# A reordered start and a reordered state space stage in a two-layer encoder kernel

## What was changed

The first weight unit is requested right behind x, ahead of the small vectors. ScalarE rounds unit 0 ahead of the scaled copies of the transposes, and unit 1 between their halves; VectorE does the remainders in the same places. TensorE runs the first group of the norm's transposes ahead of the transposition of the small vectors, which moves to another bank. In the state space stage VectorE copies the first state and does the scores of heads 2 and 3 ahead of the reciprocal; ScalarE copies the second state ahead of its table change; TensorE makes both carried products after head 3; and the rounding and remainder of the third output weight unit move to the end of the heads.

```diff
--- before.py
+++ after.py
@@ -368,6 +368,7 @@
 
             for t in range(NT):
                 sp.dma_start(x[:, t, :], x_in_d[t * P:(t + 1) * P, :]).then_inc(S["x_in"], 16)
+            load(U_WIN, rows(e_w_in, 0, 4, WIN_GROUPS[0][1], H), 4)
 
             n = 0
             for name in ("e_norm_mix_pre", "e_norm_ffn_pre"):
@@ -387,7 +388,7 @@
             n += 40
             sp.dma_start(vrow[n:n + 8, :], a["e_conv_b"][0].rearrange("(c p) -> c p", p=P)).then_inc(S["vrow_in"], 16)
             for c, (_, col) in enumerate(WIN_GROUPS):
-                for hf in range(2):
+                for hf in range(0 if c else 1, 2):
                     load(U_WIN + 2 * c + hf, rows(e_w_in, 4 * hf, 4, col, H), 4)
             def square(w, u0, cols):
                 for c in range(cols):
@@ -732,10 +733,11 @@
             act.wait_ge(S["consts"], 1)
             roots(0, lambda t, hf: x[:, t, hf * H:(hf + 1) * H], lambda k: act.wait_ge(S["x_in"], 16 * NT),
                   lambda t, hf: vgz[:, hf, t, :])
+            round_hi(0)
             act.wait_ge(S["vcol_ready"], 1)
-            turned(0, V_GAIN["mix0"], (0,))
-            round_hi(0)
-            turned(0, V_GAIN["mix0"], (1, 2, 3))
+            turned(0, V_GAIN["mix0"], (0, 1))
+            round_hi(1)
+            turned(0, V_GAIN["mix0"], (2, 3))
             act.wait_ge(S["ident_ready"], 1)
             A(ident_all[:, :], ident[:, :], ACT.Copy)
 
@@ -783,7 +785,7 @@
                 act.wait_ge(S["dt_ready"], 2)
                 A(dts[:, 4, :, :], dts[:, 3, :, :], ACT.Ln).then_inc(S["dt_done"], 1)
 
-            nxt = [1]
+            nxt = [2]
 
             def ahead(end, turns=None):
                 while nxt[0] < end:
@@ -862,6 +864,8 @@
                     ins = A(squ[:, t, c], B[t][:, c], ACT.Square, accum_out=nrm[:, 4 * t + h:4 * t + h + 1])
             link(ins)
             A(nrm[:, 0:8], nrm[:, 0:8], ACT.Sqrt, scale=1.0 / P, bias=epsc[:, :]).then_inc(S["root_a"], 1)
+            act.wait_ge(S["st_made"], 2)
+            A(St[1], B[4 + 3][:, :], ACT.Copy).then_inc(S["st_copied"], 1)
             A(root[:, NT:], ones[:, 0:1], ACT.Exp)
             act.wait_ge(S["inverse_a"], 1)
             for t in range(NT):
@@ -881,11 +885,6 @@
             for h in range(B_HEADS):
                 if h >= 4:
                     decays(h)
-                if h == 2:
-                    act.wait_ge(S["st_made"], 2)
-                    A(St[1], B[4 + 3][:, :], ACT.Copy).then_inc(S["st_copied"], 1)
-                if h == 3:
-                    ahead(U_WOUT0 + 3)
                 if h == 6:
 
                     turned(1, None, (0, 1))
@@ -895,6 +894,7 @@
                     for t in range(NT):
                         A(xn[:, t, H:H + 256], Y_BANKS[0][:, t * 256:(t + 1) * 256], ACT.Copy).then_inc(S["y_copied"], 1)
                 if h == 7:
+                    ahead(U_WOUT0 + 3)
                     group_squares(0)
             A(root[:, NT:], ones[:, 0:1], ACT.Sqrt)
             link(group_squares(1))
@@ -1298,7 +1298,7 @@
 
             norm(0)
             dve.wait_ge(S["vcol_t"], 1)
-            dve.tensor_copy(vcol[:, :], B[7][:, 0:V_N]).then_inc(S["vcol_ready"], 1)
+            dve.tensor_copy(vcol[:, :], B[3][:, 0:V_N]).then_inc(S["vcol_ready"], 1)
             dve.wait_ge(S["vcol_ready"], 1)
 
             raw3 = vcol[:, V_LB:V_LB + 12].rearrange("p (l h) -> p l h", l=3)
@@ -1307,9 +1307,10 @@
             for l in range(3):
                 ins = TT(lbt[:, l, :], raw3[:, l, :], lbt[:, 7, :], ALU.subtract)
             ins.then_inc(S["gates_done"], 1)
-            turned(0, V_GAIN["mix0"], (0,))
             ahead(1)
-            turned(0, V_GAIN["mix0"], (1, 2, 3))
+            turned(0, V_GAIN["mix0"], (0, 1))
+            ahead(2)
+            turned(0, V_GAIN["mix0"], (2, 3))
             def lower_bounds():
                 dve.wait_ge(S["logs_done"], 1)
                 link(TT(lbt[:, 6, :], lbt[:, 3, :], lbt[:, 4, :], ALU.add))
@@ -1535,21 +1536,19 @@
             for d in range(2):
                 TT(by_head(Xs[d]), by_head(xsn[:, d, :]), over_head(wfac[:, d, :]), ALU.mult).then_inc(S["xw_done"], 1)
 
+            dve.wait_ge(S["st_made"], 1)
+            dve.tensor_copy(St[0], B[7][:, :]).then_inc(S["st_copied"], 1)
+            scores(2)
+            scores(3)
             dve.wait_ge(S["root_a"], 1)
             dve.reciprocal(nrm[:, 0:8], nrm[:, 0:8]).then_inc(S["inverse_a"], 1)
-            for h in range(B_HEADS):
-                if h >= 2:
-                    scores(h)
-                if h == 1:
-                    dve.wait_ge(S["st_made"], 1)
-                    dve.tensor_copy(St[0], B[7][:, :]).then_inc(S["st_copied"], 1)
-                if h in (3, 4):
-
-                    t = 4 - h
+            for h in range(4, B_HEADS):
+                scores(h)
+                if h in (4, 5):
+
+                    t = 5 - h
                     dve.wait_ge(S["yo_made"], 2 - t)
                     TT(by_head(Yo[t]), by_head(B[t][:, :]), over_head(expo[:, 3 - t, :]), ALU.mult).then_inc(S["yo_scaled"], 1)
-                if h == 3:
-                    ahead(U_WOUT0 + 3)
                 if h == 6:
 
                     turned(1, None, (0, 1))
@@ -2048,9 +2048,9 @@
                                 ins = mm(o, x[:, t, cols], diags[n][:, t, :], b == 0 and t == 0, True)
                     ins.then_inc(S["turned"], 1)
 
-            def turn_norm(m, n):
-
-                turn(m, lambda: pe.wait_ge(S["diag_ready"], n + 1 if n < 4 else n), n)
+            def turn_norm(m, n, js=range(4)):
+
+                turn(m, lambda: pe.wait_ge(S["diag_ready"], n + 1 if n < 4 else n), n, js)
 
             def half_turned(m, hf):
 
@@ -2083,10 +2083,10 @@
 
 
             pe.wait_ge(S["ident_ready"], 1)
+            turn_norm(0, 0, (0,))
             pe.wait_ge(S["vrow_in"], 16 * 9)
-            pe.transpose(B[7][:, 0:V_N], vrow, ident[0:V_N, 0:V_N]).then_inc(S["vcol_t"], 1)
-            pe.wait_ge(S["vcol_ready"], 1)
-            turn_norm(0, 0)
+            pe.transpose(B[3][:, 0:V_N], vrow, ident[0:V_N, 0:V_N]).then_inc(S["vcol_t"], 1)
+            turn_norm(0, 0, (1, 2, 3))
 
             def job(j):
 
@@ -2237,10 +2237,9 @@
                 if h == 1:
                     pe.wait_ge(S["st_copied"], 1)
                     states(1)
-                if h == 2:
+                if h == 3:
                     pe.wait_ge(S["o_copied"], 2)
                     carried(0)
-                if h == 3:
                     carried(1)
 
             for hf in range(2):
```

## The program it belongs to

```python
h = rmsnorm(x, e_norm_mix_pre[j])
u = h @ e_w_in[j]
q_a, ff_a, fb_a, i_a, g_a, z_b, xbc_b, dtf_b, dtb_b = _split(u, EVEN_SPLITS)
o_a = hgrn2_mixer(q_a, ff_a, fb_a, i_a, g_a, lb_all[li], e_a_norm[j])
o_b = mamba2_mixer(z_b, xbc_b, dtf_b, dtb_b, e_conv_w[j], e_conv_b[j],
                   e_A_log[j], e_dt_bias[j], e_D[j], e_b_norm[j])
mix = jnp.concatenate([o_a, o_b], axis=-1) @ e_w_out[j]
x = x + rmsnorm(mix, e_norm_mix_post[j])

# inside mixer B, per chunk of 128 tokens and per direction (8 heads)
scores = jnp.einsum('bctgn,bcsgn->bgcts', Cc, Bc)
y_diag = jnp.einsum('bgcts,bgrcts,bcsgrp->bctgrp', scores, L, xc)
states = jnp.einsum('bcsgn,bgrcs,bcsgrp->bcgrpn', Bc, decay_states, xc)
y_off = jnp.einsum('bctgn,bcgrpn,bgrct->bctgrp', Cc, states, jnp.exp(a_cs))
```

## The kernel as it stood

| what | value |
|---|---|
| median of 3 runs | 1609.22 us (1606.08 to 1611.37) |
| profiled execution, its own time | 1606.78 us |
| profiled execution, span in the trace | 1605.0 us |
| TensorE busy | 1540.8 us (96%) |
| VectorE busy | 1289.3 us (80%) |
| ScalarE busy | 1065.7 us (66%) |
| share of TensorE in the chain that ended last | 84% |
| DMA | 445.27 MB, mean 277 GB/s |

### Its profile

One profiled execution on the slowest core, in us unless ns is written; L12 is line 12 of the kernel. 1 busy time (PEld: TensorE's weight loads), 2 busy tenths in 40 slices (PEclk: granted clock), 3 DMA queues, 4 the chain that ended last, 5 costly groups with the idle time before them and its releaser, 6 DMA issues.

```text
span 1605.0 us, 22051 instructions
## 1 busy us (share of the span) xinstructions
PE 1540.8 (96%) x8025; PEld 1304.7 (81%) x8025; DVE 1289.3 (80%) x1216; ACT 1065.7 (66%) x1032; POOL 74.1 (5%) x103
## 2 busy tenths in 40 slices
PE   7998999999899989999999999999999999999997
PEld 6986789999696668888888888888888888878876
DVE  4797575675755699899889889889889889889886
ACT  5567453344736677777777777787777777777775
POOL 3151220000000100000000000000000000000000
PEclk9998799999999999999999999999999999999999
DMA  9432276555453349999999999989999999999970
GB/s 328 154 120 79 79 205 228 184 173 189 169 184 106 113 169 354 388 369 362 376 320 357 379 376 356 375 323 358 372 376 358 374 328 359 373 354 339 387 279 27
DMA packets 201692, 445.27 MB, mean 277 GB/s; under 512 B 7183, under 2 KB 29947, under 8 KB 201643
## 3 DMA queue, kind: packets, MB, share of 16 engines
q1 hardware_dynamic: 199434, 437.34, 75.9%
q0 software_dynamic: 2208, 7.27, 1.9%
HBM read 443.51 MB, written 1.08 MB: 277 GB/s over the span
## 4 chain that ended last, share of the span: by engine, by line
PE 84%; DVE 8%; ACT 4%; issue 3%; POOL 1%; DMA 0%; SPq 0%; DVEq 0%; ACTq 0%
PE bank L1987 82%; DVE lo L1200 3%; ACT hi L683 2%; PE bank L2494 1%; ACT hT_hi L728 1%; POOL E L574 1%; DVE x L1263 0%; DVE acc L1855 0%; PE bank L2388 0%; DVE cout L1444 0%; DVE xn L1275 0%; ACT xn L705 0%; DMA xn<-in_e_conv_b 0%; DVE hT_lo L1253 0%; DVE he_lo L1779 0%
## 5 line engine op out<-in xcount | busy, mean ns | idle before, releaser
L1200 DVE TENSOR_TENSOR lo<-raw,hi 128x2048 fp32r<-128x2048 f32 x415 | 949.7, 2294 | 194.6 <-ACT hi L683 194.0
L683 ACT ACTIVATE hi<-raw 128x2048 fp32r<-128x2048 f32 x415 | 795.6, 1919 | 346.7 <-PE bank L1987 346.1
L1987 PE MATMUL bank<-hi,he_hi 128*128 128x512 f32 x896 | 354.3, 395 | 3.1 <-DVE lo L1200 1.6
L1987 PE MATMUL bank<-hi,he_lo 128*128 128x512 f32 x896 | 349.3, 390 | 0.0
L1987 PE MATMUL bank<-lo,he_hi 128*128 128x512 f32 x896 | 348.9, 389 | 0.0
L1987 PEld LDWEIGHTS bank<-hi,he_hi 128*128 128x128 f32 x896 | 168.3, 188 | 38.0 <-DVE lo L1200 3.2
L1987 PEld LDWEIGHTS bank<-hi,he_lo 128*128 128x128 f32 x896 | 168.2, 188 | 35.7
L1987 PEld LDWEIGHTS bank<-lo,he_hi 128*128 128x128 f32 x896 | 168.5, 188 | 33.5
L1987 PE MATMUL bank<-hT_hi,hi 128*128 128x256 f32 x640 | 181.9, 284 | 2.8 <-DVE hT_lo L1253 2.8
L1987 PE MATMUL bank<-hT_lo,hi 128*128 128x256 f32 x640 | 181.1, 283 | 0.0
L1987 PE MATMUL bank<-hT_hi,lo 128*128 128x256 f32 x640 | 181.1, 283 | 0.0
(11 more groups left out here) (432 smaller groups left out, 1503.9 us busy)
## 6 DMA issues: line engine op xcount, KB each, us to landing
raw<-in_o_w_exp_gate SPq DMA_DIRECT2D x112, 1024.0 KB, 5.3
raw<-in_o_w_exp_up SPq DMA_DIRECT2D x112, 1024.0 KB, 5.4
raw<-in_o_w_exp_down SPq DMA_DIRECT2D x112, 1024.0 KB, 5.2
raw<-in_e_w_in SPq DMA_DIRECT2D x16, 1024.0 KB, 10.4
raw<-in_o_w_qkv SPq DMA_DIRECT2D x12, 1024.0 KB, 5.1
raw<-in_e_w_ffn_gate SPq DMA_DIRECT2D x11, 1024.0 KB, 5.5
raw<-in_e_w_ffn_up SPq DMA_DIRECT2D x11, 1024.0 KB, 5.4
raw<-in_e_w_ffn_down SPq DMA_DIRECT2D x11, 1024.0 KB, 5.8
```

What stands on the lines that cost most here:

```text
L683: A(hi[u % SPLIT][:, :], raw[u % RAW][:, :], ACT.Copy).then_inc(S["hi_ready"], 1)
L1200: TT(lo[u % SPLIT][:, :], raw[u % RAW][:, :], hi[u % SPLIT][:, :].bitcast(F32), ALU.subtract).then_inc(S["lo_ready"], 1)
L1987: return pe.matmul(o, l, r, start=first, stop=last, skip_group_check=True)
```

## Expected

Where the change acts, one engine at a time was taken to set the pace, by dependence rather than throughput. The sum was 1609.2 - 2.2 - 2.3, about 1604.7 us, range 1600.5 to 1608.5.

## Timing with the edit

Run time stayed within half a per cent, down by 0.3%.

The changed kernel took 1604.63 us as the median of 12 runs (1601.87 to 1610.73), beside 1608.95 us for the kernel before. The ratio is 0.997, with a 95% interval of 0.9958 to 0.9983: between 2.7 and 6.8 us less. The profiled execution of the changed kernel has a span of 1604.2 us.

A forecast was written before the change was run, and what follows sets the result against it.

The forecast's parts named there:

- 2.2 us won at the start: Start, up to the first product: transposes and rounding leave the chain, less what is given back; net gain about 2.2 us.
- 2.3 us won in the state space heads: State space heads: TensorE's 3.71 us wait goes, head 3's work runs inside a remaining pause; gain about 2.3 us.
- The first size: Start: transposes and rounding off the chain, 3.9 us, less about 0.8 us for low halves behind the remainder.
- The second, an estimate for which no row was named: Start: the vector loads queue behind a unit of 1 MB, giving back about 0.9 us.
- The smaller pause: Heads: carried products still wait for ScalarE's scaled outputs, which the earlier state copy pushes back about 0.6 us.
- the way to a slower result: Heads: granted clock falls in the new pause, stays at half through the next 27 us; about 1624 us, slower 0.05.
- The moved rounding: Output unit's rounding and remainder, moved to the end of the heads: behind long output products, should cost nothing.

## Afterwards

### Why the total was right and its two terms were not

The forecast was 1604.7 us, the sum of 2.2 us won at the start and 2.3 us won in the state space heads. The kernel took 1604.63 us. The sum was right by luck, because two errors offset each other: the start gave nothing, and the heads gave about twice their term.

**Main cause.** The gain comes from the state space part, which alone measured a ratio of 0.9967 (0.9951 to 0.9983), 5.3 us. It comes only from its two moves together. With the copies, scores and carried products reordered but the rounding and remainder of the third output weight unit (the split of a 1 MB buffer into a high and a low part) left where they were, the ratio was 1.0005 (0.9991 to 1.0018). With the rounding and remainder moved and nothing else, it was 1.000 (0.9982 to 1.0018). The first move removes a pause of 3.71 us that TensorE spent on a state copy held behind a reciprocal. Without the second move the pause returns further on: ScalarE's rounding of 1.96 us stands ahead of head 4's decays, VectorE's remainder of 2.28 us stands between the scalings of the two carried halves, and TensorE's transposes wait 3.75 us for the second.

**The clock's part.** A large part of this gain is time that TensorE spent at full clock instead of half. Every run has its granted clock on record, the share of the full clock averaged over the whole kernel. With the state space part alone it was 0.9889 in the mean of 12 runs, against 0.9843 in 35 runs of the kernel before taken beside them. The two moves singly left it about where it was: 0.9863 against 0.9851 with the rounding left in place, 0.9854 against 0.9862 with the rounding moved alone. The mean times differ by 5.4 us, and the clock's share of that depends on the price of the clock. A clock higher by 0.0046 over 1605 us is 14.8 us less at half clock.

| price read from | price | clock | order |
|---|---|---|---|
| the 35 runs of the kernel before: 24 at 0.980 to 0.984 took 1612.7 us on average, 8 at 0.989 or 0.990 took 1605.7 | 1.0 us for 0.001 | 4.6 us | 0.8 us |
| the stretch of the heads in four traces, told below | 0.2 us for 1 us at half clock | 3.0 us | 2.4 us |
| idle products that filled the old pause, with no reordering: clock up by 0.0039 to 0.9882, mean time 2.0 us lower (ratio 0.9989, 0.9973 to 1.0005) | 0.5 us for 0.001 | 2.3 us | 3.1 us |

So by these readings the order by itself is worth 0.8 to 3.1 us.

**The start: the term was mis-sized.** The prediction took 3.1 us net off the chain behind the small vectors, by starting the transposes and the rounding earlier, and gave back 0.9 us for vectors that queue behind a 1 MB weight unit. The first size was near. In the old order the first product followed the vectors' transposition by 8.84 to 8.85 us in all six traces that have it; in the new order by 5.40 and 5.41 us, 3.4 us less. The second, an estimate for which no row was named, was wrong by a factor of four. The vectors' transposition began at 9.79 to 11.81 us in those six traces, 10.9 on average, and at 14.24 and 14.76 us with the unit ahead of them, 3.6 us later. So the first product stood at 19.7 us on average before and at 19.65 and 20.16 us after, and the start part alone measured 1.000 (0.9983 to 1.0016). The trace of before, which I worked from, had the earliest start of the six, 18.63 us. Asking for the vectors first does not mend it: with that order put back they were transposed at 11.36 us, but the unit was rounded only from 13.55 us on, and the first product came at 19.50 us. The start needs both, and one queue brings one late. The Trainium skill, DMA: Bandwidth & Descriptors, section on queues, rings and completion order, says that on each DMA engine the descriptors of one queue are taken in the order of the ring; the traces agree, with the vectors 3.6 us later behind the unit.

**The heads: the order came out as forecast in outline, but the clock was left out.** The forecast was that the pause goes, that a smaller one stays in front of the carried products, and that head 3's work, 2.06 us, moves into it. The smaller pause was there, 2.95 us. But 2.06 us was a reading at half clock (0.50 in that stretch of the trace of before): in the changed kernel head 3's broadcast and products took 1.3 us, from 157.43 us on. In the stretch from the first state's products to the transposes behind the first output products, the old order took 34.35 us and the new one 31.93 us in two traces with equal time at half clock (10.3 and 10.2 us). That is 2.4 us for the order, close to the forecast, yet not made up as forecast: the old order in that trace also lost 1.65 us to scores that VectorE made behind the remainder, a wait that is absent in the new order's trace. The rest of what the stretch gained against the trace of before goes with the granted clock. In the trace of before this stretch had 27.3 us at half clock and took 37.89 us; in the three traces of the new order it had 6.8, 10.2 and 13.7 us and took 31.09, 31.93 and 32.60 us. Each microsecond at half clock cost about 0.2 us, by the old order (3.54 us over 17.0) as by the new (1.51 over 6.9). The clock had a place in the forecast only as the way to a slower result, and it went the other way.

**The moved rounding: a step that failed.** Moving the third output unit's rounding and remainder to the end of the heads was called free, and no gain was put on it. It is free where it now stands, but left where it was it takes the whole gain back. The prediction asked what the move would cost in its new place and not what it was holding up in its old one, once TensorE's pause ahead of it was gone.

**What stays open.** The split between clock and order is known only within these bounds, and single traces do not narrow it. From the first product of the input projection to the end of the stretch of the heads, the trace of before took 169.38 us and the changed kernel 165.52, but the trace with the new start and the old order of the heads took 165.30. Its clock was 0.99 ahead of the stretch, where the changed kernel's was 0.96. Why the new order keeps the clock higher is not shown. A shorter pause is not enough: with the first state's copy moved alone, the pause of 3.71 us became two of 1.5 us, and the clock did not rise (0.9853 against 0.9851).

### What to carry to other kernels

When a change removes a pause, look for what each other engine does next on the same chain: the next wait can be as long as the one removed (here 3.75 us for 3.71), and two moves that gain nothing singly (1.000 and 1.0005) can gain 0.33% together. A request put ahead of others on one queue moves their landing by more than its own share suggests, so find out whether the stage needs all of them before it starts. A trace is one execution: read an arrival time from several before a term of a sum rests on it, and set the granted clock of every run beside its time before a gain is put down to the order of the work.

### What the runs showed of the hardware

The time at half clock was not a matter of the instructions alone: in the same order of work it was 27.3 us in one trace of the state space heads and 10.3 us in another. Over the whole kernel before, the granted clock ranged from 0.980 to 0.990 in 35 runs, and the time from 1615.46 to 1604.39 us with it. In the trace of before TensorE was busy for 17.03 of 18 us at a granted clock of 0.50, and with only the rounding moved for 16.82 of 18 us, also at 0.50. So the clock did not rise although the engine was busy nearly all the time. The Trainium skill, TensorE: Matmul & The Clock Gate, Part 1, says that activity releases the throttle, which is the half clock; in these two stretches the measured clock stayed down for 18 us of it, and the measurement decides.

A request of 1 MB made 3.1 us earlier landed only about half a microsecond earlier. In the tile view of the weight buffers, the first unit of the kernel before, asked for at 4.84 us, landed after 8.0 us, at 12.8:

```profile
DMA to landing us min/median/max: 8.0/8.0/8.0
```

In the changed kernel, asked for at 1.70 us, it landed after 10.6 us, at 12.3:

```profile
DMA to landing us min/median/max: 10.6/10.6/10.6
```

The other traces agree: asked for at 4.84 us it landed after 8.1 to 8.8 us in six more, and asked for at 1.70 us after 11.4 us in one more.
